# Phase 2 of a bidirectional encoder block: a merge in halves, a state product between the halves of a projection, and the last projection in two parts

**Profiler page.** How to read it: one execution, slowest core, us unless ns; L and a number is a source line. 1 busy time by engine, 2 the same in 40 slices (tenths; PEclk the granted TensorE clock), 3 DMA queues, 4 the chain that set the end, 5 groups by cost and what they waited for, 6 DMA issues and landing times.

```text
span 1546.6 us, 29843 instructions; the slowest of 8 cores (1542.7 to 1546.6 us)
## 1 busy us (share of the span) xinstructions
PE 1448.6 (94%) x11387; PEld 1070.5 (69%) x11468; DVE 948.8 (61%) x1392; ACT 822.1 (53%) x1205; POOL 32.6 (2%) x63
## 2 busy tenths in 40 slices
PE   5649999999999999999889999999999999999996
PEld 0327777777777677777577777877778877788774
DVE  1136898898988788887634465444554445544454
ACT  1145676777777677766434544445444454444541
POOL 1100000000000000000000000000000000000000
PEclk9789999999999999999999999999999999999998
DMA  9994556555555432217962333223342233322211
GB/s 268 185 169 104 150 146 177 164 148 152 166 170 151 130 117 110 110 69 227 323 200 81 112 137 121 99 83 103 136 139 94 86 106 137 137 83 87 99 56 55
DMA packets 63853, 208.16 MB, mean 135 GB/s; under 512 B 10134, under 2 KB 12182, under 8 KB 57822
## 3 DMA queue, kind: packets, MB, share of 16 engines
q1 hardware_dynamic: 48304, 184.77, 34.9%
q0 software_dynamic: 15408, 21.47, 10.0%
HBM read 158.99 MB, written 79.18 MB: 154 GB/s over the span
## 4 chain that ended last, share of the span: by engine, by line
PE 61%; DVE 19%; issue 7%; DMA 5%; ACT 5%; another core or an unknown queue 1%; DVEq 1%; ACTq 0%; POOL 0%; SPq 0%; POOLq 0%
PE ps L663 29%; PE ps L656 14%; PE ps L530 10%; PE ps L523 3%; DVE G L1179 3%; DMA W<-w_in 3%; DVE hT L1163 2%; DVE T L1086 2%; DMA W<-w_ada 2%; DVE qk L1103 2%; DVE Cb L1113 1%; DVE Cf L1113 1%; DVE tmm L1313 1%; DMA s_sb<-Sb 1%
## 5 line engine op out<-in xcount | busy, mean ns | idle before, releaser
L530 PE MATMUL ps<-hT,W 128*128 128x256 bf16 x3072 | 349.8, 273 | 15.3 <-DMA W<-w_in 9.3
L530 PEld LDWEIGHTS ps<-hT,W 128*128 128x128 bf16 x3072 | 298.9, 98 | 64.0 <-issue 22.5
L523 PE MATMUL ps<-W,hT 128*128 128x512 bf16 x976 | 225.0, 384 | 25.2 <-DMA W<-w_in 21.1
L663 PE MATMUL ps<-hT,W 128*128 128x256 bf16 x2048 | 230.3, 273 | 2.0 <-DVE wsT L1305 1.7
L663 PEld LDWEIGHTS ps<-hT,W 128*128 128x128 bf16 x2048 | 200.3, 98 | 29.3 <-issue 3.2
L523 PEld LDWEIGHTS ps<-W,hT 128*128 128x128 bf16 x1024 | 99.2, 99 | 136.7 <-issue 32.6
L1349 DVE SCALAR_TENSOR_TENSOR qk<-qk,ps 128x1024 f32<-128x1024 f32 x32 | 39.1, 1221 | 246.9 <-PE ps L663 246.9
L656 PE MATMUL ps<-W,vb 128*128 128x512 bf16 x496 | 113.8, 383 | 9.2 <-DVE T L1282 5.9
L656 PE MATMUL ps<-W,hT 128*128 128x512 bf16 x495 | 113.9, 383 | 7.7 <-DVE tmm L1313 6.4
L663 PE MATMUL ps<-Cf,W 128*128 128x256 bf16 x1024 | 114.4, 273 | 0.0
L663 PEld LDWEIGHTS ps<-Cf,W 128*128 128x128 bf16 x1024 | 100.2, 98 | 11.6
(11 more groups left out here) (168 smaller groups left out, 2234.7 us busy)
## 6 DMA issues: line engine op xcount, KB each, us to landing
xt<-x SPq DMA_DIRECT2D x32, 512.0 KB, 5.8
s_qk<-qk SPq DMA_DIRECT2D x16, 1024.0 KB, 4.9
xt<-s_qk SPq DMA_DIRECT2D x16, 1024.0 KB, 5.7
W<-s_wst SPq DMA_DIRECT2D x6, 2048.0 KB, 14.9
W<-w_ada SPq DMA_DIRECT2D x8, 1024.0 KB, 16.9
W<-w_in POOLq DMA_DIRECT2D x4, 2048.0 KB, 49.2
s_hts<-hT SPq DMA_DIRECT2D x16, 512.0 KB, 3.1
s_v<-vb SPq DMA_DIRECT2D x16, 512.0 KB, 2.6
```

Source lines behind the costliest of these rows:

```text
L523: ins = e.matmul(P[pr][:, H[n]], lhsT=h[:, kc, k * 128:(k + 1) * 128], rhs=W[:, kc, H[n]], start=(kc == 0), stop=(kc == 7))
L530: ins = e.matmul(P[pr][:, m * ST:(m + 1) * ST], lhsT=W[:, kc, c0 + m * 128:c0 + (m + 1) * 128], rhs=h[:, kc, :], start=(kc == 0), stop=(kc ...
L663: ins = e.matmul(P[pr][:, m * ST:(m + 1) * ST], lhsT=W[:, kc, c0 + m * 128:c0 + (m + 1) * 128], rhs=h[:, kc, :], start=(kc == 0), stop=(kc ...
```

**Old kernel.**

- time, median of 3 runs: 1548.87 us (1547.79 to 1551.06)
- the profiled execution's own time: 1548.11 us
- its span on the slowest core: 1546.6 us
- spans of the 8 cores: 1542.7 to 1546.6 us
- granted TensorE clock, mean by core: 0.975 to 0.981
- TensorE busy (matmul): 1448.6 us, 94%
- VectorE busy: 948.8 us, 61%
- ScalarE busy: 822.1 us, 53%
- share of the chain that ended last: TensorE, VectorE, ScalarE: 61%, 19%, 5%
- one step of phase 2 in the chain of waits: 48.25 us

**Task.**

```python
def _layer(x, c, ...):                       # x: (16, 2048, 1024) float32
    h = _rmsnorm(x, norm_g) * (1.0 + scale) + shift
    q, k, v, z_gla, ra_f, ra_b, u, vs, z_gmlp, m_gla, m_gmlp = split(h @ w_in)
    ...
    o_fw = _gla_chunked(q, k, v, log_a_f, strict=False)
    o_bw = flip(_gla_chunked(flip(q), flip(k), flip(v), flip(log_a_b), strict=True))
    o = rms_normalised(o_fw + o_bw) * gla_norm_g
    y_gla = (o * silu(z_gla)) @ w_br_gla
    ...
    y_gmlp = (u * sg * silu(z_gmlp)) @ w_br_gmlp
    merged = sigmoid(m_gla) * y_gla + sigmoid(m_gmlp) * y_gmlp
    return x + gate * (merged @ w_out)       # then a final rmsnorm over the rows
```

**Patch.** In every step, the last 32 matmuls of the gMLP projection signal once after 16 of them, and merge(s, 1) multiplies tile b in two halves of 512 columns, one after each signal. In steps 1 to 15 the second state product kv(s, 1) is issued between the two column halves of the output projection of block 0, where it was issued behind both. After the last step, the output projection of both blocks is computed first over the contraction blocks kc = 0 to 3 for all four output halves, which need only the first merged half of mrgT, and then over kc = 4 to 7.

```diff
         def pe_phase2(e):
+            def tm_part(pr, W, h, k, n, kcs):
+                for kc in kcs:
+                    ins = e.matmul(P[pr][:, H[n]], lhsT=h[:, kc, k * 128:(k + 1) * 128], rhs=W[:, kc, H[n]],
+                                   start=(kc == 0), stop=(kc == 7))
+                return ins
...
                     e.wait_ge(v_bm, 2 * j + 2)
+                    e.wait_ge(v_bh, j + 1)
                     tm(b, Wst, h, 0).then_inc(r_zg, 1)
...
-                if j >= 0:
+                if 1 <= s < NST:
                     if j == 0:
                         e.wait_ge(ld_w2[W_O], 16)
-                    if s < NST:
-                        e.wait_ge(v_cp, 2 * s + 2)
-                    else:
-                        e.wait_ge(v_bg, 2 * j + 2)
+                    e.wait_ge(v_cp, 2 * s + 2)
                     e.wait_ge(v_mrg, 2 * j + 2)
-                    tm(c, Wqk, mrgT, 0).then_inc(r_wo, 1)
-                if 1 <= s < NST:
+                    tm_part(c, Wqk, mrgT, 0, 0, range(8))
                     if has_kv(s, 1):
                         e.wait_ge(v_T, n_state(s, 0) + 1)
                         kv(s, 1)
-                    e.wait_ge(v_cp, 2 * s + 2)
+                    tm_part(c, Wqk, mrgT, 0, 1, range(8)).then_inc(r_wo, 1)
                     e.wait_ge(b_zg, 2 * s + 1)
                     gla_out(s, 1)
-                if j >= 0:
-                    if s < NST:
-                        e.wait_ge(v_T, n_kv(s))
-                    else:
-                        e.wait_ge(v_bm, 2 * j + 1)
+                    e.wait_ge(v_T, n_kv(s))
                     tm(d, Wqk, mrgT, 1).then_inc(r_wo, 1)
+                if s == NST:
+                    e.wait_ge(v_bg, 2 * j + 2)
+                    e.wait_ge(v_mrg, 2 * j + 1)
+                    for k in range(2):
+                        for n in range(2):
+                            tm_part((c, d)[k], Wqk, mrgT, k, n, range(4))
+                    e.wait_ge(v_mrg, 2 * j + 2)
+                    for k in range(2):
+                        tm_part((c, d)[k], Wqk, mrgT, k, 0, range(4, 8))
+                        tm_part((c, d)[k], Wqk, mrgT, k, 1, range(4, 8)).then_inc(r_wo, 1)
...
-                    fm(b, Wv, prodT2[s % 2], 512).then_inc(r_bm, 1)
+                    fm(b, Wv, prodT2[s % 2], 512, range(2)).then_inc(r_bh, 1)
+                    fm(b, Wv, prodT2[s % 2], 512, range(2, 4)).then_inc(r_bm, 1)
...
             def merge(s, n):
-                e.wait_ge(r_bm, 2 * s + n + 1)
                 e.wait_ge(b_mm, 2 * s + n + 1)
-                e.scalar_tensor_tensor(out=tmm[n][:], in0=tmm[n][:], scalar=1.0, in1=P[(d, b)[n]][:, :],
-                                       op0=ALU.add, op1=ALU.mult).then_inc(v_bm, 1)
+                if n == 0:
...
+                else:
+                    e.wait_ge(r_bh, s + 1)
+                    e.scalar_tensor_tensor(out=tmm[1][:, H[0]], in0=tmm[1][:, H[0]], scalar=1.0, in1=P[b][:, H[0]],
+                                           op0=ALU.add, op1=ALU.mult).then_inc(v_bh, 1)
+                    e.wait_ge(r_bm, 2 * s + 2)
+                    e.scalar_tensor_tensor(out=tmm[1][:, H[1]], in0=tmm[1][:, H[1]], scalar=1.0, in1=P[b][:, H[1]],
+                                           op0=ALU.add, op1=ALU.mult).then_inc(v_bm, 1)
+                    e.wait_ge(v_bh, s + 1)
```

More of the change, by code:

```diff
@@ L231, in build_program @@
         (v_cp, v_T, v_Ts, v_wo, v_xr, v_og, v_bg, v_bm, v_mrg, v_fin) = sems("v_", "cp T Ts wo xr og bg bm mrg fin")
+        r_bh, v_bh = sems("", "r_bh v_bh")
         ld_fg, ld_qk, ld_v, ld_sb = sems("", "ld_fg ld_qk ld_v ld_sb")
@@ L652, in pe_phase2, with fm @@
         def pe_phase2(e):
-            def tm(pr, W, h, k):
[L654 to L661, removed]
+            def tm_part(pr, W, h, k, n, kcs):
[3 more added lines that the diff above has]
+                return ins
+            def tm(pr, W, h, k):
+                tm_part(pr, W, h, k, 0, range(8))
+                return tm_part(pr, W, h, k, 1, range(8))
+            def fm(pr, W, h, c0, ms=range(4)):
+                for m in ms:
                     for kc in range(8):
@@ L1310, in merge @@
             def merge(s, n):
-                e.wait_ge(r_bm, 2 * s + n + 1)
                 e.wait_ge(b_mm, 2 * s + n + 1)
-                e.scalar_tensor_tensor(out=tmm[n][:], in0=tmm[n][:], scalar=1.0, in1=P[(d, b)[n]][:, :],
-                                       op0=ALU.add, op1=ALU.mult).then_inc(v_bm, 1)
+                if n == 0:
+                    e.wait_ge(r_bm, 2 * s + 1)
+                    e.scalar_tensor_tensor(out=tmm[0][:], in0=tmm[0][:], scalar=1.0, in1=P[d][:, :],
+                                           op0=ALU.add, op1=ALU.mult).then_inc(v_bm, 1)
[5 more added lines that the diff above has]
+                    e.scalar_tensor_tensor(out=tmm[1][:, H[1]], in0=tmm[1][:, H[1]], scalar=1.0, in1=P[b][:, H[1]],
+                                           op0=ALU.add, op1=ALU.mult).then_inc(v_bm, 1)
+                    e.wait_ge(v_bh, s + 1)
                 e.wait_ge(v_bm, 2 * s + n + 1)
```

**Predicted.** TensorE was taken to bound phase 2, doing little but matmuls with short waits. Gains of 6.4 (merge), 3.7 (state) and 3.9 us (end) sum to 14.0 us, so 1534.9 us, range 1531 to 1540.

**Outcome.** New time over old: 0.991, so faster.

The changed kernel takes 0.991 times the time of the kernel before (95% interval 0.9894 to 0.9926), that is about 14 us less: its three undisturbed runs took 1534.87, 1536.83 and 1537.10 us, the kernel before 1550.24 us in the median of 7. In the other four runs of the changed kernel the cores of one die had a lower granted clock, and they are left out of the ratio. The forecast was 1534.9 us (1531 to 1540), worked out from a time before of 1548.87 us; the direction, the size and the range held.

What follows compares the result with a forecast made beforehand.

Steps and rivals of the forecast that it cites:

- The merge wait goes: Phase 2 steps: TensorE's 15 waits of 0.4 us for the second merge product vanish by halving it, 6.4 us.
- The state wait goes and a part returns: Phase 2 steps: 13 waits of 0.5 us for state sum T vanish, 5.9 us; a new wait returns 2.2; net 3.7.
- Give-back: Before TensorE's next projection after the gated projection: a new wait of some 0.17 us, 13 times, costs 2.2 us.
- The end: Last projection: 3.1 us idle and the slow matmul start go; TensorE ends 4.8 us sooner, VectorE limits net to 3.9.
- The strongest way to no gain: Both waits return whole behind 1.2 us VectorE operations; only the end's 3.9 us minus some 2 for semaphores remains, 1547 us.
- the idea that most of the gain lies at the start of phase 2: Experiments' rival B: most gain arises where cores wait for stored states, before the first merge; steps hardly change; no chance given.

**Why the prediction was right, and where its terms were off.**

The main cause of the measured gain, about 14 us, is that TensorE no longer stands still at three places. From the first merge of phase 2 on it did nothing but matmuls apart from two short waits in each step, one for VectorE's merge product (tmm) and one for VectorE's state sum (T), and one stop of about 3 us ahead of the last output projection. From the start of the second merge product in the first step of phase 2 (after the change, of its last half) to the end of the span, the slowest core took 743.0 us before and 728.6 after: 14.4 us less. Of these, 10.2 us come from the steps (0.73 to 0.74 us in each of the 13 steps that had both waits, 0.37 in the two that had only the wait for the merge product), and 4.2 us from the end, counted from the start of the last half of the last merge product (22.0 to 17.8 us). The forecast was 14.0 us, with terms of 6.4, 3.7 and 3.9 us for the merge, the state product and the end. Read in the same way, the three parts made alone give 5.6, 4.6 and 4.2 us, and these make up the 14.4. (The merge in halves alone also shortens the end by 0.6 us, but the last projection in two parts alone has the whole 4.2 us without it.) So the first term was 0.8 us too large and the other two 0.9 and 0.3 us too small: that the sum came so close is partly luck. Their times alone fell by 9.6, 5.9 and 4.0 us, which is 19.5 in all and more than the whole change brought. These three falls lean on the same runs of the kernel before, 1553.5 us in the median against 1550.24 us in the runs that the whole change was compared with; how much of the surplus this explains stays open.

**The merge wait goes, forecast 6.4 us.** Right in mechanism. With the merge in halves alone, the wait for the merge product vanished and the step fell by 0.37 us, 5.6 us in 15 steps. The term was too large since it was read from a core whose trace lacks the first matmul behind each wait, which shows 0.43 us where a complete core shows 0.21. The gain lies between these, because the records of matmuls overlap: the transposes ahead of the wait start 0.056 us apart, and each is recorded as 0.22 us long, so that idle time counted from the end of the last one misses 0.16 us of the pause. Counted from start to start, the wait costs 0.37 us, as measured.

**The state wait goes and a part returns, forecast 5.9 - 2.2 = 3.7 us.** The mechanism was right, the size missed by a quarter. With the second state product between the halves of the output projection alone, 13 steps fell by 0.35 us, 4.6 us. The removed wait was over-read in the same way (0.45 us, where it costs 0.40 from start to start), and the returned part was over-read by more. The new wait was placed correctly: VectorE waits 0.66 us for the normalisation factors, its output gate of block 1 ends at 1204.20, and TensorE's weight loads start again at 1204.32. But the forecast took the 0.39 us that lay before the change between the end of this gate (1206.68) and the next projection (1207.07) as nearly the least there can be. After the change it was 0.15 us: the projection started at 1204.35, 3.49 us after the one ahead of it (1200.86), against 3.45 us before the change (1203.62 to 1207.07), where no wait stood. Where cores with complete records wait for VectorE, they too start 0.14 us after its end. That outweighed a smaller miss the other way: VectorE finished the gate 3.15 us after the factors before and 3.03 us after the change, so it gained 0.12 us and not the 0.25 of the forecast. With the output gate of block 1 moved ahead of VectorE's gating of block 0 in the changed kernel, the wait was gone, and the step gained just 0.03 to 0.04 us. Give-back: 0.5 us in 13 steps, not 2.2. The Trainium skill, in TensorE: Matmul & The Clock Gate, section "Step-by-step: what each phase is for", says that TensorE pulls weight loads ahead of matmuls in progress. The trace agrees: the loads of the projection at 1200.86 start at 1200.64, 0.22 us ahead of its matmuls, and where a pause of 0.34 us instead of the usual 0.12 takes this lead away, the matmuls lose 0.04.

**The end, forecast 3.9 us.** Right: 4.2 us. With the last projection in two parts over the contraction alone, the end was 17.8 us long against 22.0, so this part needs nothing of the other two. After its last merge matmul TensorE needed 4.8 us less to its end (1536.10 - 1524.40 = 11.7 us before, and about 6.9 us after the change), and four VectorE operations of 5.0 us in a row kept 0.6 us of that. Of the 4.8 us, about 3.1 are idle time and 1.7 the lower clock behind it (31 matmuls in 8.54 us against 6.85), and this second part was not there on all cores of kernels with the same stop (last section).

**The strongest way to no gain, forecast 1547 us: the waits return whole, and the added signals cost some 2 us.** Neither happened. The wait view shows no wait of TensorE between 825 and 1515 us, and the split operations added no gap: the chain of waits shows 1.73 us for each half of the projection and 0.44 us for the product between them.

**What the forecast left out is how late the cores reach the first merge.** The profiled spans differ by 11.0 us, less than 14.4, because the slowest core of the changed kernel started the second merge product of the first step 3.4 us later (807.0 against 803.6). Between the cores that moment ranged from 792 to 807 us after the change, and from 800 to 804 before. It isn't the change: in the kernel with the last projection alone altered, whose work up to there is that of the kernel before, it ranged from 800 to 808.5. The chain of waits shows what varies (start, duration): the wait for the stored states at the start of phase 2, on the slowest core before,

```profile
756.89 17.50 DMA s_sb<-Sb
```

after,

```profile
763.40 16.14 DMA s_sb<-Sb
```

and with the last projection alone altered:

```profile
759.37 19.03 DMA s_sb<-Sb
```

On core 6 of the changed kernel the chain has no such wait at all, and that core ended at 1520.6 us. So the idea that most of the gain lies at the start of phase 2 falls: the steps and the end account for the gain, and a full step of one kernel is the same to 0.02 us on nearly every core and step. But the start moves single executions by several microseconds. It may be why the merge in halves alone measured 9.6 us where its steps and end account for 6.2, which is not shown: in its one profile the slowest core reached the first merge later, at 805.7 us. Whether the start is on average a little sooner in the changed kernel stays open: there is one profile of each kernel, and none was run for that question.

**What to carry to other kernels.**

When one engine is busy without a break, a wait of 0.4 us in a loop is worth nearly its full length (0.37 and 0.35 us here), and removing two waits of one loop adds up where, as here, the helper engine still has slack between them. Size such a wait from the start of one matmul to the start of the next, less the usual distance, and look for x15 where 16 were issued before trusting a wait. At a kernel's end, split the last product over the half of the contraction that is ready: here it filled the idle time and kept the clock, but the gain was limited by what the next engine had to do one after the other. And add up single changes by their steps and stages: at 0.3 to 0.6% of the time, how late the cores reach a phase moves a run by as much as the change.

**What the runs showed of the hardware.**

The clock after the last idle time was not the same on all cores. Before the last projection TensorE stood still for 2.95 us on the kernel before (on the cores with complete records) and also with the state product alone moved; yet the 32 matmuls took 8.5 to 8.8 us on all eight cores of the first and on one core of the second, and about 7.07 us on its other seven. With the merge halved alone, where the stop was 2.34 us, five cores were slow and three were not. Timelines of one core of each, first the kernel before (core 1), then the state product alone moved (core 3), then the merge alone in halves (core 3):

```profile
1526.90 8.63 PE L656 MATMUL ps<-W,vb 128*128 128x512 bf16 x32 [2.95 <-DVE vb L1321]
```

```profile
1526.33 7.07 PE L655 MATMUL ps<-W,vb 128*128 128x512 bf16 x32 [2.95 <-DVE vb L1322]
```

```profile
1523.27 8.75 PE L656 MATMUL ps<-W,vb 128*128 128x512 bf16 x32 [2.34 <-DVE vb L1336]
```

So behind a stop of this length the 32 matmuls took either their usual time or about 1.7 us more; what decides between the two is not shown. Without a stop none was slow: in the three kernels with the last projection in two parts the last 32 matmuls took about 7.07 us on all 24 cores. The Trainium skill, in TensorE: Matmul & The Clock Gate, section "What's actually happening", says that the number of slow matmuls at a start varies between runs of the same kernel. Here it varied behind a stop, between the cores of one execution, from none to enough to cost 1.7 us.

VectorE's product of a PSUM tile and an SBUF tile took 0.69 us for 512 columns and 1.22 us for 1024. Halving the tile therefore adds about 0.15 us of VectorE work in all, an estimate from these two (2 x 0.69 - 1.22), and it shortens what stands behind the last matmul by 0.53 us.
